# Seven filter taps of a depthwise convolution moved to other places in VectorE's order of work

**Profile.** The page is one execution under the profiler, slowest core; times in us unless marked ns, Lnnn a source line. Parts: engine busy times, 40 slices in busy tenths (PEclk is TensorE's granted clock), DMA queues, the critical chain, the costliest instruction groups (busy, mean ns, idle before and its releaser), DMA issues.

```text
span 3811.2 us, 64012 instructions; the slowest of 8 cores (3802.0 to 3811.2 us)
## 1 busy us (share of the span) xinstructions
PE 3687.8 (97%) x23523; PEld 1848.2 (48%) x23953; DVE 2530.5 (66%) x3167; ACT 1240.4 (33%) x2089; POOL 149.0 (4%) x279
## 2 busy tenths in 40 slices
PE   7999999999999999999999999999999999999998
PEld 3444454544444455544444444545444444445544
DVE  5988745444688836886579895454437886478825
ACT  3212322223355403554322222222233552055502
POOL 0000000000000000000000000000000000000000
PEclk9999999999999999999999999999999999999999
DMA  9425244447544485445773334443484445754464
GB/s 226 89 53 91 36 90 79 74 78 192 127 83 82 105 201 125 84 81 134 188 156 74 62 56 72 81 79 74 98 222 83 84 79 141 190 101 87 78 165 129
DMA packets 89183, 412.56 MB, mean 108 GB/s; under 512 B 9904, under 2 KB 25520, under 8 KB 62512
## 3 DMA queue, kind: packets, MB, share of 16 engines
q0 software_dynamic: 40624, 272.91, 39.5%
q1 hardware_dynamic: 27936, 83.66, 7.0%
q10 hardware_dynamic: 20320, 51.87, 3.7%
HBM read 620.38 MB, written 60.91 MB: 179 GB/s over the span
## 4 chain that ended last, share of the span: by engine, by line
PE 79%; DVE 13%; issue 5%; DMA 1%; ACT 1%; SPq 0%; DVEq 0%; ACTq 0%
PE PS L570 41%; PE PS L383 11%; PE PS L374 11%; DVE AR L1346 7%; DVE AR L1343 5%; PE PS L384 2%; PE PS L668 2%; PE PS L662 2%; PE PS L476 2%; PE PS L638 1%; PE PS L738 1%; PE PS L832 1%; DMA AR<-xp 1%; PE PS L760 1%; PE PS L656 0%
## 5 line engine op out<-in xcount | busy, mean ns | idle before, releaser
L570 PE MATMUL PS<-AR 128*128 128x512 bf16 x8461 | 1889.9, 379 | 50.4 <-DVE AR L1343 31.9
L570 PEld LDWEIGHTS PS<-AR 128*128 128x128 bf16 x8715 | 840.3, 98 | 1041.7 <-issue 60.3
L1343 DVE TENSOR_TENSOR AR<-AR 128x512 bf16<-128x512 bf16 (+14 forms) x1261 | 1013.5, 827 | 326.3 <-ACT AR L1102 204.8
L1343 DVE TENSOR_TENSOR AR<-PS,AR 128x512 f32<-128x512 f32 (+10 forms) x840 | 577.2, 702 | 825.6 <-ACT AR L1102 301.3
L1346 DVE SCALAR_TENSOR_TENSOR AR<-AR 128x1137 f32<-128x1137 f32 (+6 forms) x954 | 928.4, 1013 | 86.0 <-ACT AR L1177 39.3
L383 PE MATMUL PS<-AR 128*128 128x512 bf16 x2587 | 695.2, 382 | 7.9 <-DVE AR L1365 3.1
L374 PE MATMUL PS<-AR 128*128 128x512 bf16 x2532 | 598.6, 384 | 36.8 <-DVE AR L1365 18.5
L384 PE MATMUL PS<-AR 128*128 128x81 bf16 (+2 forms) x2672 | 535.6, 201 | 4.6
L383 PEld LDWEIGHTS PS<-AR 128*128 128x128 bf16 x2672 | 260.9, 98 | 330.3 <-issue 16.0
L374 PEld LDWEIGHTS PS<-AR 128*128 128x128 bf16 x2608 | 247.8, 99 | 325.9 <-issue 43.7
L1177 ACT ACTIVATE AR<-AR 128x1137 f32<-128x1137 f32 x176 | 219.1, 1245 | 186.7 <-DVE AR L1343 178.0
(11 more groups left out here) (145 smaller groups left out, 1648.6 us busy)
## 6 DMA issues: line engine op xcount, KB each, us to landing
AR<-wb POOLq DMA_DIRECT2D x152, 1024.0 KB, 7.7
AR<-wb POOLq DMA_DIRECT2D x22, 2048.0 KB, 16.5
x_d<-AR ACTq DMA_DIRECT2D x80, 552.5 KB, 11.3
AR<-x_d SPq DMA_DIRECT2D x80, 552.5 KB, 5.7
AR<-wd POOLq DMA_DIRECT2D x24, 1408.0 KB, 13.0
AR<-wr POOLq DMA_DIRECT2D x48, 256.0 KB, 5.6
AR<-x SPq DMA_DIRECT2D x16, 552.5 KB, 6.8
AR<-wd POOLq DMA_DIRECT2D x8, 896.0 KB, 9.0
```

The costliest lines, as they stand in the source:

```text
L570: i = e.matmul(ps, lhs(k), rhs(k), start=fresh and k == 0, stop=k == n - 1, skip_group_check=True)
L1343: return D.done(e.tensor_tensor(out=out, in0=in0, in1=in1, op=op), *name)
```

**Old kernel.**

- median of three runs: 3821.83 us (3821.35 to 3827.25)
- profiled execution: 3812.75 us
- span of its slowest core (core 6): 3811.2 us, the eight from 3802.0 to 3811.2
- granted TensorE clock, mean of that core: 0.994
- PE (TensorE matmul) busy: 3687.8 us, 97% of the span
- DVE (VectorE) busy: 2530.5 us, 66%
- ACT (ScalarE) busy: 1240.4 us, 33%
- VectorE's scalar_tensor_tensor (L1346, the taps among them): x954, 928.4 us

**Reference program.**

```python
xn = rmsnorm(x, norm_mix[l])
a_in, a_gate, g_u, g_v, c_b, c_c, c_h, p_in, gate_logits = split(xn @ w_in[l])
a, st = causal_dwconv(a_in * sigmoid(a_gate), past_conf[l], conf_dw[l])    # 31 taps, 512 channels
br_a = silu(layernorm(a, ln_g, ln_b)) @ w_branch[l, 0]                     # the norm needs all 512 channels
...
pm, st = multiscale_pool(p_in, past_pool[l], start_pos)                    # windows 2, 4, 8, 16
br_d = (pm @ pool_w[l] * pool_scale[l]) @ w_branch[l, 3]
g = sigmoid(gate_logits).reshape(B, T, 4, D_MODEL)
merged = g[:, :, 0] * br_a + g[:, :, 1] * br_b + g[:, :, 2] * br_c + g[:, :, 3] * br_d
x = x + merged @ w_o[l]
```

**Change tried.** In VectorE's program one tap is put ahead of each of the four pooling steps, one ahead of the first gate tile's product, and two more behind the third gate tile. The number of taps is the same, so seven fewer are left for the place behind the eighth gate tile. No other engine's program is changed but for the counts that it waits for.

```diff
@@ -1564,6 +1564,7 @@
                         e.wait_ge(s.ov_landed, 16 * (l + 1))
                         if l == 1:
                             D.done(e.memset(PBUF[:, 0:15], 0.0))
+                    taps(1)
                     e.wait_ge(s.act_done, at["pb", l, c])
                     e.wait_ge(s.act_done, at["hdc", l, c])
                     own()
@@ -1672,7 +1674,7 @@
                                 tt(out, ACC[mi][:, a:b_], sg[:, a:b_], ADD, "mg", l, ph, mi)
                         at["sum", l, "n", n] = D.n
                         if n < 12:
-                            taps((5, 5, 3, 5, 5, 2, 6, 124, 0, 0, 0, 0)[n])
+                            taps((5, 5, 5, 5, 5, 2, 6, 124, 0, 0, 0, 0)[n])
                         if n == 3:
                             e.wait_ge(s.act_done, at["lsq", l, 1])
                             tt(LSUM, S2[0], S2[1], ADD)
```

**Outcome.** About level: a run takes 0.47% less time than it did.

The changed kernel took 3802.81 us (median), the kernel before 3821.59 us beside it: a ratio of 0.9953, 95% interval 0.9939 to 0.9966. That is 18.8 us less, with 13 to 23 us inside the interval. Some executions had one die at a lower clock throughout; all times and traces used here leave them, or that die's cores, out.

The account below looks back on a forecast made before the run. The prediction took TensorE to bound the kernel. Its terms, 4.79 + 0.34 + 7.38 + 2.5 + 1.3 = 16.3 us gained, led to a forecast of 3806 us, range 3803 to 3812.

Parts of the forecast that it names:

- The stall and its end: TensorE's idle time ahead of the two f32 sums, 4.79 and 0.34 us in layer 0, 7.38 in layer 1, would go.
- The new places: Moved taps fit VectorE's idle time, except at the first pooling step; no new stall, at most one or two microseconds.
- The strongest way to a slower kernel: Five taps ahead of pooling and first gate product stall TensorE, 28 us in two layers, about 3834 us; slower: chance 0.03.
- The low clock: Low clock behind the stalls would go too, saving 2.5 us in layer 1, about 1.3 us in layer 0.

**Why the prediction was right in its sum and wrong in one of its steps.**

**Main cause.** TensorE had nothing to do in each layer until VectorE had finished the last filter taps and the two sums behind them. With seven taps of 1.42 us moved ahead, each sum is ready when TensorE gets to it. These two sums, one over the channels and one over their squares, are taken over the partitions by f32 matmuls against a block of ones, "the f32 block". From TensorE's arrival to the end of its last f32 matmul it went from 10.83 to 4.08 us in layer 0 and from 13.74 to 4.07 us in layer 1, 16.4 us together. Measured were 18.8 us (3821.59 to 3802.81 us, ratio 0.9953, 0.9939 to 0.9966), and the 16.4 us lie inside that interval of 13 to 23 us.

**The stall and its end: right.** The prediction read idle times of 4.79, 0.34 and 7.38 us as waits for VectorE's taps and expected them to vanish. They did, on all eight cores. The 4.79 and 7.38 us stood on every core, the 0.34 us on the slowest alone (0.24 us or less on the others). With only two taps moved they shrank to 1.95 and 4.79 us, by 2.8 and 2.6 us for two taps of 1.42 us. So each tap ahead of the sums cost TensorE its own length, which is why a reorder without a microsecond of VectorE's work removed could pay. The Trainium skill, in "Perfetto Trace Analysis", section "Optimization Strategies", advises that where the matmul engine is idle for another engine, that engine is what to optimize. This case's trace agrees on where the time lies; here VectorE, busy 66% of the span before and 67% after, did not have to get faster, only to do this work earlier.

**The new places: right.** The prediction expected the moved taps to fit into VectorE's idle time, with at most one or two microseconds lost. Before the second pooling step of layer 0 VectorE's idle went from 2.11 to 1.01 us, and before the fourth gate product from 3.14 to 0.55 us; both still wait. The first pooling step, which has no idle time ahead of it, was expected to be delayed by one tap without reaching TensorE. That holds too: TensorE's way from its last earlier stop, ahead of that step, to the f32 block took 192.9 and 193.6 us in the two layers before and 192.6 and 193.5 us after. With the seven taps left out instead of moved, the kernel had a ratio to the kernel before of 0.9958 (0.9939 to 0.9978), beside 0.9955 for the changed kernel, so it was not faster. The strongest way to a slower kernel, in which the five taps ahead of pooling and the first gate product stall TensorE for 28 us, did not happen: with those five alone the kernel took 3801.6 and 3803.5 us in two runs, against a median of 3817.0 us for the kernel before beside them.

**The low clock: a wrong reason for a right amount.** The prediction added 2.5 and 1.3 us because the f32 matmuls behind the stall ran at a granted clock of 0.51 in layer 1 and took 2.05 instead of 1.10 us in layer 0. That step failed. With TensorE kept busy by extra matmuls through the stall, the same f32 matmuls took 1.10 us, and the kernel's time did not move (ratio 1.0005, 0.9992 to 1.0017), since TensorE now waited 1.35 us for the second sum. What the prediction missed is that wait: VectorE needs 3.9 us from the sum of the channels to the sum of the squares (one product and two additions), TensorE at full clock only 2.0 us. The end of the f32 block was set by the later of VectorE's two buffers, and the slow matmuls ran in its shadow. In layer 1 of the kernel before, core 6, TensorE starts the second sum at 2272.72, and the addition that it needs ends at 2269.94 + 2.53 = 2272.47:

```profile
2270.64 1.92 PE L383 MATMUL PS<-AR 128*128 128x512 f32 x2
2272.35 0.56 PE L384 MATMUL PS<-AR 128*128 128x81 f32 x2
2272.72 1.68 PE L374 MATMUL PS<-AR 128*128 128x512 f32 x2
...
2269.94 2.53 DVE L1343 TENSOR_TENSOR AR<-AR 128x1105 f32<-128x1105 f32 x2
```

The low clock outlasted the wait by little: in layer 0 on three of eight cores by about 1 us (11.7 to 11.9 us instead of 10.8), in layer 1 on all eight by 0.2 to 0.6 us (the second sum's first pair took 1.24 to 1.68 instead of 1.10 us). Beyond the first stalls the gain was 6.75 - 4.79 = 2.0 us in layer 0 and 9.67 - 7.38 = 2.3 us in layer 1, against 1.6 us (1.3 and the 0.34 us stall) and 2.5 us in the prediction. But 3.9 - 2.0 = 1.9 us of each is the wait for the second buffer, which leaves the low clock 0.1 and 0.4 us. The sum came out at 16.3 us, by luck in this part. That it is the second buffer showed with six taps moved: the first wait was gone, but TensorE still waited 1.09 us ahead of the second sum in layer 1, and only the seventh tap removed it.

The granted clock was 0.51 behind the stall of 7.38 us and 1.00 in the same place when the stall was filled, and the same f32 pair took 1.92 us at the one level and 1.02 us at the other. The Trainium skill states in "TensorE: Matmul & The Clock Gate", section "What's actually happening", that an idle TensorE falls to 1.2 GHz and a busy one is let up to 2.4 GHz. The trace agrees. The Trainium skill's "TensorE: Matmul & The Clock Gate", section "HAM oscillation — how this bites in real kernels", prices such a stretch at half of its throttled time. The prediction worked in the same way from the rows. The runs do not bear it out in layer 1, where the block took 13.74 us at the low clock and 13.62 us when filled, because the slow matmuls overlapped a wait.

**The size.** 3806 us was forecast as the likeliest, 16 us below the earlier median of 3821.83 us, and 18.8 us were measured. The median lies 0.2 us below the range of 3803 to 3812 us. The difference of 2.5 us between forecast and measured gain is inside the measurement: the traces' own count, from TensorE's arrival at the f32 sums to the next phase, is 16.45 us, and a second set of the changed kernel gave a ratio of 0.9955. What makes up the 2.3 us between the traces and the median is not shown.

**What to carry to other kernels.**

When one engine waits for a chain of results from another, ask when the last of them is ready, not the first: the first stall shows in the trace, and a later one can hide behind slow or low-clock work in between. To price a low clock behind a stall, look at what the engine would have met next at full clock. And when an in-order engine has fill-in work with no consumer of its own until a late point, spread it over every earlier idle gap that is longer than one piece of it, until the last buffer is early enough (here seven pieces; with six the last buffer was still 1.1 us late in one layer).

**What the runs showed of the hardware that was not expected.**

- The low clock after a stall is not the same on all cores. With two taps moved and a stall of 1.95 us in layer 0, three cores ran the second f32 sum at full speed (block of 8.00 us) and five at the low clock (9.96 to 9.98 us). In the kernel before, layer 0's block took 10.8 us on five cores and 11.7 to 11.9 us on three.
- The clock can fall after the stall is over. On core 0 with two taps moved, the granted clock was 1.00 through the idle stretch from 2256.0 to 2260.7 us and 0.56 in the 3.9 us of work that followed:

```profile
2256.00:2260.70 4.70, 0.00 (x0) 0.00 (x0) 4.59 (x8) 1.52 (x3) 0.00 (x0) 1.00 0.00 0
2260.70:2264.60 3.90, 3.77 (x6) 1.57 (x6) 3.61 (x4) 1.24 (x3) 0.00 (x0) 0.56 0.00 0
```

  In the kernel before, core 6, it fell while TensorE still stood: 0.65 on the mean over the stall of 7.38 us, 0.94 over that of 4.79 us.

- The stretch between the two layers' sums, in which no program's order was changed up to layer 1's pooling, differed by 3.8 us (1802.4 and 1798.6 us, medians of eight cores) between two profiles of the same kernel, from a cause that is not shown. That is a quarter of the traces' gain, so stage lengths taken on each core settled what medians of whole runs could not.
